# Reordering the query rope, its transposes and two affine hooks in the sliding-window attention of a two-layer decoder trunk

### Which function is being tuned?

```python
x = layer_norm(ALPHA * x + (1.0 + g_m) * y, ln_mlp_g[0], ln_mlp_b[0])   # xn * g + b: "affine"
h = x * (1.0 + sc_a) + sh_a

def sliding_window_attention(h, w_qkv, b_qkv, sinks, w_o, b_o, cos, sin):
    H, KV, G, d = 32, 4, 8, 64
    qkv = h @ w_qkv + b_qkv                       # 256 x 2560: q 2048, k 256, v 256
    q, k, v = ...                                 # split, reshaped to heads
    q = apply_rope(q, cos, sin) * (d ** -0.5)     # [x1*cos - x2*sin, x2*cos + x1*sin]
    k = apply_rope(k, cos, sin)
    s = jnp.einsum('bnqkgd,bnjkd->bnkgqj', qb, kw)     # two blocks of 128 queries
    s = jnp.where(valid, s, -jnp.inf)                  # causal, window of 128
    m = jnp.maximum(jnp.max(s, axis=-1, keepdims=True), sink)
    e = jnp.exp(s - m)
    p = e / (jnp.sum(e, axis=-1, keepdims=True) + jnp.exp(sink - m))
    o = jnp.einsum('bnkgqj,bnjkd->bnqkgd', p, vw)
    return o.reshape(B, S, H * d) @ w_o + b_o
```

### What does the change do?

In three engines' queues, work of the layer-1 attention moves between steps:

- VectorE: in block 49 the affines of columns 2 and 3 run after steps 2 and 5 instead of 4 and 6, so the first of them stands ahead of `rope_k` (which stays behind split 3). In blocks 50 to 53 `first` is called as `before`, ahead of the attention's part of step 3, instead of as a hook behind it. `second` stays a hook of step 4.
- TensorE: the two transposes of the queries follow steps 1 and 2 instead of 2 and 3. The transposes of the keys stay at 2 and 3.
- ScalarE: the copies of the query transposes follow splits 5 and 6 instead of 6 and 7. The load of the first query bias moves from block 50, step 0, to block 49, step 4; two other row loads move to step 7.

```diff
@@ ScalarE
-            block_(hooks={0: load_affine(2), 1: load_affine(3), 5: v_place, 6: k_turned(0), 7: k_turned(1)})
+            block_(hooks={0: load_affine(2), 1: load_affine(3), 4: load_qkv_bias(0), 5: v_place, 6: k_turned(0), 7: k_turned(1)})
             for i in range(1, 4):
-                hk = {4: load_qkv_bias(i), 6: turned_pair(q_b[(i - 1) % 2], 49 + i, 0, SCALE_B),
-                      7: turned_pair(q_b[(i - 1) % 2], 49 + i, 1, SCALE_B)}
-                if i == 1:
-                    hk[0] = load_qkv_bias(0)
+                hk = {4: load_qkv_bias(i), 5: turned_pair(q_b[(i - 1) % 2], 49 + i, 0, SCALE_B),
+                      6: turned_pair(q_b[(i - 1) % 2], 49 + i, 1, SCALE_B)}
                 if i == 2:
-                    hk[5] = load_gate_bias_b(0)
+                    hk[7] = load_gate_bias_b(0)
                 block_(hooks=hk, beside=attend_b)
-            block_(hooks={5: load_out_bias(0), 6: turned_pair(q_b[1], 53, 0, SCALE_B),
-                          7: turned_pair(q_b[1], 53, 1, SCALE_B)}, beside=attend_b)
+            block_(hooks={5: turned_pair(q_b[1], 53, 0, SCALE_B), 6: turned_pair(q_b[1], 53, 1, SCALE_B),
+                          7: load_out_bias(0)}, beside=attend_b)
@@ VectorE
-            block_(before=rope_k, at=3, ada=ADA_B[1], hooks={4: affine(2, 2), 6: affine(2, 3)})
+            block_(before=rope_k, at=3, ada=ADA_B[1], hooks={2: affine(2, 2), 5: affine(2, 3)})
             for i in range(4):
                 first, second = rope_q(i)
-                block_(ada=ADA_B[2 + i], hooks={3: lambda: first(49 + i, (49 + i) % 2), 4: second}, beside=attend_b)
+                block_(before=first, at=3, ada=ADA_B[2 + i], hooks={4: second}, beside=attend_b)
@@ TensorE
             for i in range(3):
                 block_(h_hi, h_lo, needs={0: t_taken}, beside=attend_b,
-                       hooks={2: turn_pair(R_b, 0, q_there(i)), 3: turn_pair(R_b, 1, q_there(i))})
-            block_pair(attend_b, {2: turn_pair(R_b, 0, q_there(3)), 3: turn_pair(R_b, 1, q_there(3)), 14: gate_sum},
+                       hooks={1: turn_pair(R_b, 0, q_there(i)), 2: turn_pair(R_b, 1, q_there(i))})
+            block_pair(attend_b, {1: turn_pair(R_b, 0, q_there(3)), 2: turn_pair(R_b, 1, q_there(3)), 14: gate_sum},
                        lambda n: 36 + 4 * n + 4)
```

### What did one profiled run look like?

One profiled execution on the slowest core, in us unless ns is written; L12 is line 12 of the kernel. 1 busy time (PEld: TensorE's weight loads), 2 busy tenths in 40 slices (PEclk: granted clock), 3 DMA queues, 4 the chain that ended last, 5 costly groups with the idle time before them and its releaser, 6 DMA issues.

```text
span 2298.9 us, 25574 instructions
## 1 busy us (share of the span) xinstructions
PE 2154.8 (94%) x9876; PEld 1778.7 (77%) x9876; DVE 1677.2 (73%) x1749; ACT 1000.2 (44%) x1334; POOL 38.7 (2%) x51
## 2 busy tenths in 40 slices
PE   0299999999999999999999899999999999999997
PEld 0278888787888888888888678877888888888886
DVE  6898888786887777677776888886565465555557
ACT  0045444436433443443443645536444443443543
POOL 0000000000000000000000000000000000000000
PEclk9999999999999999999999999999999999999998
DMA  9987888786989888889886674465666666666663
GB/s 347 398 292 280 304 296 295 276 277 212 326 321 334 300 327 299 327 309 329 292 295 205 219 263 177 169 207 187 218 231 202 226 230 201 219 219 221 210 213 125
DMA packets 253581, 596.38 MB, mean 259 GB/s; under 512 B 13378, under 2 KB 14740, under 8 KB 253204
## 3 DMA queue, kind: packets, MB, share of 16 engines
q1 hardware_dynamic: 246692, 579.81, 71.5%
q10 hardware_dynamic: 6768, 14.95, 2.3%
HBM read 592.60 MB, written 2.10 MB: 259 GB/s over the span
## 4 chain that ended last, share of the span: by engine, by line
PE 87%; DVE 9%; issue 2%; ACT 1%; DMA 0%; SPq 0%; DVEq 0%; POOL 0%; ACTq 0%
PE pair L1458 25%; PE pair L1460 25%; PE pair L1459 25%; DVE acc L789 4%; DVE w_lo L772 1%; PE pair L1636 1%; PE turn L1369 1%; PE pair L1638 1%; PE pair L1637 1%; PE turn L1381 1%; PE pair L1478 1%; PE pair L1479 1%; PE pair L1480 1%; PE turn L1691 1%; ACT work L560 1%
## 5 line engine op out<-in xcount | busy, mean ns | idle before, releaser
L772 DVE TENSOR_TENSOR w_lo<-raw,w_hi 128x1024 fp32r<-128x1024 f32 x712 | 862.9, 1223 | 454.2 <-ACT w_hi L423 447.5
L423 ACT ACTIVATE w_hi<-raw 128x1024 fp32r<-128x1024 f32 x712 | 744.6, 1060 | 1014.9 <-PE pair L1460 834.1
L1458 PE MATMUL pair<-w_hi,h_hi 128*128 128x512 f32 x1520 | 606.6, 399 | 5.6 <-DVE w_lo L772 5.6
L1460 PE MATMUL pair<-w_hi,h_lo 128*128 128x512 f32 x1520 | 593.3, 390 | 0.0
L1459 PE MATMUL pair<-w_lo,h_hi 128*128 128x512 f32 x1520 | 592.5, 390 | 0.0
L1458 PE MATMUL pair<-w_hi,f_hi 128*128 128x512 f32 x1088 | 426.4, 392 | 0.0
L1460 PE MATMUL pair<-w_hi,f_lo 128*128 128x512 f32 x1088 | 423.6, 389 | 0.0
L1459 PE MATMUL pair<-w_lo,f_hi 128*128 128x512 f32 x1088 | 423.3, 389 | 0.0
L789 DVE SCALAR_TENSOR_TENSOR acc<-ada_w,cvec,acc 128x1024 f32<-128x1024 f32 x300 | 383.5, 1278 | 0.1
L1458 PEld LDWEIGHTS pair<-w_hi,h_hi 128*128 128x128 f32 x1520 | 286.1, 188 | 65.1 <-DVE w_lo L772 6.9
L1460 PEld LDWEIGHTS pair<-w_hi,h_lo 128*128 128x128 f32 x1520 | 285.7, 188 | 61.0
(11 more groups left out here) (161 smaller groups left out, 1399.8 us busy)
## 6 DMA issues: line engine op xcount, KB each, us to landing
ada_w<-in_w_ada_dram SPq DMA_DIRECT2D x320, 512.0 KB, 5.8
raw<-in_w_up_dram SPq DMA_DIRECT2D x128, 1024.0 KB, 6.3
raw<-in_w_down_dram SPq DMA_DIRECT2D x128, 1024.0 KB, 5.9
raw<-in_a_w_qkv_dram SPq DMA_DIRECT2D x48, 1024.0 KB, 7.5
ada_pre<-in_w_ada_dram SPq DMA_DIRECT2D x64, 512.0 KB, 6.7
raw<-in_b_w_qkv_dram SPq DMA_DIRECT2D x20, 1024.0 KB, 5.8
raw<-in_a_w_o_dram SPq DMA_DIRECT2D x16, 1024.0 KB, 6.5
raw<-in_b_w_o_dram SPq DMA_DIRECT2D x16, 1024.0 KB, 6.2
```

Source lines behind the costliest of these rows:

```text
L423: act.activation(w_hi[:, n % SPLITS], raw[:, q, 2 * part:2 * part + 2], ACT.Copy).then_inc(hi_ready, 1)
L772: dve.tensor_tensor(w_lo[:, n % SPLITS], raw[:, q, 2 * part:2 * part + 2], w_hi[:, n % SPLITS].bitcast(F32), ALU.subtract).then_inc(lo_rea ...
L1458: pe.matmul(o, hi[:, kt, at], w_hi[:, n % SPLITS, k], start=kt == 0, stop=False)
L1460: mm = pe.matmul(o, lo[:, kt, at], w_hi[:, n % SPLITS, k], start=False, stop=kt == KT - 1)
```

### How long did it take before?

| | before |
|---|---|
| median of 3 runs | 2298.75 us (2297.82 to 2300.7) |
| profiled execution: time, span | 2300.7 us, 2298.9 us |
| granted TensorE clock, mean | 0.993 |
| PE busy | 2154.8 us (94%) |
| DVE busy | 1677.2 us (73%) |
| ACT busy | 1000.2 us (44%) |
| chain that ended last | PE 87%, DVE 9%, issue 2%, ACT 1% |

### What was predicted before the run?

TensorE's matmuls were taken to set the pace, stopping only where VectorE's in-order queue is late. The terms 2.6 + 1.8 + 3.1 - 1.2 gave +6.3 us on 2298.75 us, so 2305.0 us, between 2301.0 and 2309.0 us.

### What happened to the run time?

New time over old: 1.0053, so slower.

| | before | changed |
|---|---|---|
| median | 2299.72 us (4 runs, 2297.82 to 2300.95) | 2311.42 us (4 runs, 2307.98 to 2313.95) |
| profiled execution: time, span | 2300.7 us, 2298.9 us | 2311.08 us, 2309.0 us |
| PE, DVE, ACT busy | 2154.8, 1677.2, 1000.2 us | 2158.3, 1677.8, 1000.9 us |
| granted TensorE clock, mean | 0.993 | 0.991 |

The ratio of the changed kernel to the one before is 1.0053 (95% interval 1.0040 to 1.0065): slower, by about 12 us. VectorE and ScalarE do the same work for the same time. The loss is TensorE's: it waits longer, and for some of the time it runs at half its clock.

A forecast was written before the change was run, and what follows sets the result against it.

The forecast's parts named there:

- The affine ahead of the key rope: Block 49: two affine operations take 2.6 us of VectorE's queue, so TensorE's key transpose starts 2.6 us later.
- The first query transpose moves up a step but its input does not: Block 50: input comes no step sooner; 2.72 us more wait, about 0.9 us given back; +1.8 us.
- Bias add and swapped products ahead of the attention residual: Blocks 51 to 53: values matmul waits about 2.1 us, a 1.08 us wait goes; net +1.0 us each, +3.1 us.
- The wait of 1.2 us in the paired block: Paired block: step 4 no longer meets the copy of the transpose ahead of it, so 1.21 us goes.
- the sum: Blocks 49 to 53: 2.6 + 1.8 + 3.1 - 1.2 = +6.3 us on 2298.75 us, so 2305.0 us.

### Why was the prediction wrong: the waits were right, the clock behind them was left out?

The forecast was +6.3 us (2305.0 us, range 2301 to 2309); measured were 2311.42 us against 2299.72 us, +11.7 us, and 8.9 us more than the kernel before when it was timed again.

**The main cause.** The change puts VectorE's work into an order in which TensorE waits longer for it, and behind those waits TensorE ran at half its clock. In the trace the blocks concerned lose 11.5 us. With unread matmuls in the longer waits, which left the waits' ends where they were (the key transpose at 1316.87 against 1316.88 us), the granted clock stayed at 1.00 and the same blocks lost 5.1 us. So 5.1 us are waits and 6.4 us are half clock, four times, 1.3 to 1.7 us each. In medians taken on one chip the filling took away 4.2 us of 8.9 us (2309.3 us to 2305.11 us, against 2300.39 us for the kernel before); why that is less than the 6.4 us of the traces is not shown, and how often the clock falls differs from one execution to the next. With its waits filled the kernel ran at 2305.11 us, beside the forecast of 2305.0 us; part of that closeness is luck, as the base was 1.6 us higher there than the one the forecast started from.

**What was forecast of each place, and what came:**

- *The affine ahead of the key rope delays the key transpose by 2.6 us.* Right: +2.62 us with the wait filled by unread matmuls. In the changed kernel the wait of 4.05 us was followed by a granted clock of 0.57 over 4 us, and the place cost 3.93 us.
- *The first query transpose moves up a step but its input does not: +1.8 us.* Right: +2.0 us, in an execution that kept its clock there. With the transposes moved alone, it started at 1338.25 us, 0.04 us earlier than it did one step lower in the queue. A consumer that is moved up past its input only changes which matmuls stand behind the wait.
- *Bias add and swapped products ahead of the attention residual make the values matmul wait 2.1 us, net +1.0 us in each of three blocks.* The wait was right (2.01 us each), the net a little high without the clock (+0.6 us), and far too low with it (+2.3 us). With only this part of the change the kernel took 2308.15 us against 2299.74 us, so it is the dearest of the three parts; the affines alone gave +3.0 us and the transposes alone +4.2 us. The parts add up to 15.6 us, more than the whole. Some of that is seen in block 50: the transposes alone cost 4.0 us there, 2.7 us of wait and 1.3 us of half clock, and in the whole change 2.0 us, since the late key transpose had already held TensorE back (0.7 us less wait) and the clock held in that execution. The rest was not traced.
- *The wait of 1.2 us in the paired block goes away.* Right: it is missing from the changed kernel's waits, and with the transposes moved alone that block ran 1.2 us faster.

**The step that failed** is the sum: it priced a wait by its length, as if TensorE went on behind it at full clock, and so put the clock at nothing without a reason. The waits of the kernel before inside these blocks, of 1.1 to 1.9 us, left the clock at 1.00. But its trace held two longer waits close by, and half clock behind both (first instruction behind the wait, then busy us and instructions of PE, PEld, DVE, ACT, POOL, granted clock, DMA share, GB/s):

```profile
1271.40 0.47 PE L1478 MATMUL pair<-w_hi,h_hi 128*128 128x512 f32 x1 [2.57 <-issue]
1503.90 0.49 PE L1636 MATMUL pair<-w_hi,f_hi 128*128 128x512 f32 x1 [2.15 <-DVE f_lo L1287]
```

```profile
1272.00:1276.00 4.00, 4.00 (x12) 3.17 (x11) 2.75 (x4) 2.42 (x4) 0.00 (x0) 0.57 0.83 325
1504.00:1508.00 4.00, 4.00 (x11) 3.15 (x12) 1.07 (x1) 0.00 (x0) 0.00 (x0) 0.57 0.85 258
```

The forecast made waits of 4.0, about 3.1 and three times 2.1 us out of waits of 1.4 us and less, and these rows could have told it what such waits cost: 0.57 over 4 us is 3.4 us at half clock, up to 1.7 us of work each time. A term of four times 1.3 to 1.7 us, as measured afterwards, would have put the sum at 11.5 to 13.1 us, about where the median came out.

The Trainium skill, in "TensorE: Matmul & The Clock Gate", section "What's actually happening", says that "the default state is throttled, and activity releases the throttle", with 1.2 and 2.4 GHz as the two levels. The trace agrees: 0.57 over the 4 us behind the wait, 1.00 in the next 4 us, and 1.00 throughout once matmuls filled the wait. The same page, in "HAM oscillation — how this bites in real kernels", says that a loop that waits each time pays the transition each time; in the changed kernel the three blocks with the same 2.01 us wait paid it three times, but with only the bias add moved two of the three paid.

**What is open.** Whether a given wait costs the clock varies from one execution to the next. The 3.3 us wait of block 50 kept it in one profile of the changed kernel and lost it in the other. Between 1268 and 1535 us the eight profiles of this case hold more such cases: the 2.0 us waits of blocks 51 to 53 were followed by half clock in eight cases of nine, the 2.57 us wait near 1271 us in seven of eight, the 2.15 us wait between 1503 and 1516 us in four of eight, the 1.9 us wait near 1303 us in two of eight, and waits of 1.45 us or less in none. Fifteen runs of the changed kernel fall into two heaps: 2308.0 to 2311.1 us at a mean clock of 0.991 or 0.992, and 2312.7 to 2314.5 us at 0.990. What decides it was not tried. And of the 12 us of the median, the profiled execution shows 10.1 us, since it happened to keep its clock near 1504 us, where the kernel before had lost it (1.6 us).

### What carries over to other kernels?

Where the matmul engine is the bound, price a new wait as its length plus what the clock does behind it: here a wait of 2.0 us could cost 1.7 us more, 3.7 us in all (an estimate by adding the two). Look in the kernel's own trace for the granted clock behind its longest waits. Move a consumer up in its queue only if its input comes earlier too; look for the last instruction ahead of the input in the producer's queue and ask whether that has moved. And before long work is put ahead of short work in one engine's queue, see who waits for the short piece: 2.7 us of rope ahead of a 0.4 us residual made the tensor engine stand still for 2.0 us in three blocks.

### What did the runs show of the hardware?

- Behind most waits of 2.0 to 4.1 us, not all, TensorE ran for 3.4 us at half clock (0.57 over 4 us, 0.79 over 8 us), and then at full clock again; each time cost 1.3 to 1.7 us.
- Shorter idle time was not safe either: a 1.9 us wait near 1303 us kept the clock in the profile of the kernel before and lost it in two others (0.79 over 1300 to 1308 us).
- Matmuls of 128x512 whose result nobody reads kept the clock: 15 took 3.56 us, and the kernel with all waits filled was 4.2 us faster than the one without.
- Half clock ahead of a wait can hide in it: with it near 1304 us, the key transpose waited 2.4 us in place of 4.05 us, and block 49 still ended 2.6 us later than in the kernel before, as it did with no half clock at all.
